# A bias row spread by a load, and column set-up behind the first tile's norm, in the opening of a one-layer hybrid decoder on eight cores

## The diff under test

The weight row's load becomes the first in ScalarE's queue, ahead of the constants. The row of ones for the spreading matmuls is no longer read from the constants but written by GpSimd into a tile that is unused until later (`C2s`). Only the weight row is spread by TensorE, and ScalarE copies it bank by bank, behind tile 0's norm scalars. The bias row is spread by a load from memory (1 MB written, the row read for each partition), put between the loads of tiles 0 and 1. The transposes of the column vectors and of the convolution state go behind tile 0's transposes, the copies that use them behind tile 1's norm on VectorE and behind tile 0's move on ScalarE.

```diff
+        one_row = C2s[0:1].rearrange("p h s -> p (h s)")
...
@@ ln0_T
                 if t == 0:
-                    e.wait_ge(bc_b, 1)
+                    e.wait_ge(bc_a, 4)
...
@@ tensor_program
-            e.wait_ge(ld_cst, 16)
-            e.wait_ge(ld_row, 32)
+            e.wait_ge(rows_one, 1)
+            e.wait_ge(ld_row, 16)
             for x in range(4):
-                ins = e.matmul(ps[:, 4 + x, :], lhsT=ones[0:1, :], rhs=lnrow[:, 512 * x:512 * (x + 1)], start=True, stop=True)
-            ins.then_inc(bc_t.sem)
-            e.wait_ge(bc_a, 1)
-            for x in range(4, 8):
-                ins = e.matmul(ps[:, x, :], lhsT=ones[0:1, :], rhs=lnrow[:, 512 * x:512 * (x + 1)], start=True, stop=True)
-            ins.then_inc(bc_t.sem)
-            e.wait_ge(ld_vec, 64)
-            e.transpose(out=ps[:, 1, 0:56], in_=vecs[0:56, :], identity=ident[:56, :56]).then_inc(vec_t)
-            e.wait_ge(ld_sc, 16)
-            for j in range(8):
-                ins = e.transpose(out=ps[:, 0, j * 32:(j + 1) * 32], in_=scin[:, j * 128:(j + 1) * 128], identity=ident[:32, :32])
-            ins.then_inc(sct_t)
+                e.matmul(ps[:, (4 + x) % 8, :], lhsT=one_row, rhs=lnrow[:, 512 * x:512 * (x + 1)], start=True, stop=True).then_inc(bc_t.sem)
             for t in range(NLN + 3):
                 if t < NLN:
                     ln0_T(t)
                 if t == 0:
+                    e.wait_ge(ld_vec, 64)
+                    e.transpose(out=ps[:, 1, 0:56], in_=vecs[0:56, :], identity=ident[:56, :56]).then_inc(vec_t)
+                    e.wait_ge(ld_sc, 16)
+                    for j in range(8):
+                        ins = e.transpose(out=ps[:, 0, j * 32:(j + 1) * 32], in_=scin[:, j * 128:(j + 1) * 128], identity=ident[:32, :32])
+                    ins.then_inc(sct_t)
                     e.wait_ge(sct_a, 1)
                     e.wait_ge(vec_c, 1)
...
@@ scalar_program
+            e.dma_start(out=lnrow[:, 0:2048], in_=ln0_g.rearrange("(o c) -> o c", o=1)).then_inc(ld_row, 16)
             e.dma_start(out=cst[:], in_=consts_d).then_inc(ld_cst, 16)
-            e.dma_start(out=lnrow[:, 0:2048], in_=ln0_g.rearrange("(o c) -> o c", o=1)).then_inc(ld_row, 16)
-            e.dma_start(out=lnrow[:, 2048:4096], in_=ln0_b.rearrange("(o c) -> o c", o=1)).then_inc(ld_row, 16)
...
-            e.wait_ge(bc_t.sem, bc_t.at["A"])
-            act(lnA, ps[:, 4:8, :].rearrange("p b c -> p (b c)"), AF.Copy).then_inc(bc_a)
             ln0_norm(0)
-            e.wait_ge(bc_t.sem, bc_t.at["B"])
-            act(lnB, ps[:, 4:8, :].rearrange("p b c -> p (b c)"), AF.Copy).then_inc(bc_b)
+            for x in range(4):
+                e.wait_ge(bc_t.sem, bc_t.at[x])
+                act(lnA[:, 512 * x:512 * (x + 1)], ps[:, 4 + x, :], AF.Copy).then_inc(bc_a)
             ln0_norm(1)
-            e.wait_ge(sct_t, 1)
-            act(scT.rearrange("p j s -> p (j s)"), ps[:, 0, 0:256], AF.Copy).then_inc(sct_a)
             for t in range(NLN + 4):
                 if t + 2 < NLN:
                     ln0_norm(t + 2)
                 if t < NLN:
                     ln0_evac(t)
+                if t == 0:
+                    e.wait_ge(sct_t, 1)
+                    act(scT.rearrange("p j s -> p (j s)"), ps[:, 0, 0:256], AF.Copy).then_inc(sct_a)
...
@@ vector_program (ln0_out waits for bc_a at 4 and for ld_bias in place of bc_b)
             ln0_stats(0)
+            e.wait_ge(ld_cst, 16)
+            e.tensor_copy(out=identb[:], in_=ident)
             ln0_stats(1)
+            ln0_out(0)
+            ln0_out(1)
             e.wait_ge(vec_t, 1)
             e.tensor_copy(out=bfr, in_=ps[:, 1, 0:8])
...
             e.tensor_copy(out=lp[:].rearrange("p r h -> p (r h)"), in_=ps[:, 1, 40:56]).then_inc(vec_c)
-            e.wait_ge(ld_cst, 16)
-            e.tensor_copy(out=identb[:], in_=ident)
             e.wait_ge(vec_c, 1)
             scalar(bfneg, bfr, -1.0, ALU.mult)
             tensor(oml, lp[:, 1, :], lp[:, 0, :], ALU.subtract).then_inc(lb_d)
-            ln0_out(0)
-            ln0_out(1)
...
@@ gpsimd_program
+            e.memset(one_row, 1.0).then_inc(rows_one)
             load_units(0, 2)
...
@@ sync_program
                 e.dma_start(out=xst[t % 3][:LN_ROWS[t]], in_=xsrc[t]).then_inc(ld_x[t % 3], 16)
+                if t == 0:
+                    e.dma_start(out=lnB, in_=ln0_b.partition_broadcast(128)).then_inc(ld_bias, 16)
```

More of the change, by code:

```diff
@@ L466, in build_nc @@
         f_t1 = sem("f_t1"); f_c1 = sem("f_c1"); f_t2 = sem("f_t2"); f_c2 = sem("f_c2"); st_c = sem("st_c")
-        ld_A = sem("ld_A"); ld_B = sem("ld_B"); ld_row = sem("ld_row"); bc_t = sig("bc_t", "AB"); bc_a = sem("bc_a"); bc_b = sem("bc_b"); ln_sc = sem("ln_sc")
+        ld_A = sem("ld_A"); ld_B = sem("ld_B"); ld_row = sem("ld_row"); rows_one = sem("rows_one"); bc_t = sig("bc_t", range(4)); bc_a = sem("bc_a"); ld_bias = sem("ld_bias"); ln_sc = sem("ln_sc")
         ld_r = [sem("ld_r%d" % i) for i in range(9)]
@@ L1197, in ln0_out @@
                 if t == 0:
-                    e.wait_ge(bc_a, 1)
+                    e.wait_ge(bc_a, 4)
                 fused(xst[t % 3][:R], xst[t % 3][:R], mv_[q][:R, 0:1], lnA[:R], ALU.subtract, ALU.mult).then_inc(ln_g.sem)
                 if t == 0:
-                    e.wait_ge(bc_b, 1)
+                    e.wait_ge(ld_bias, 16)
                 if t >= 2:
```

## What the kernel has to compute

```python
def _layernorm(x, g, b):
    xf = x.astype(jnp.float32)
    mu = jnp.mean(xf, axis=-1, keepdims=True)
    var = jnp.mean(jnp.square(xf - mu), axis=-1, keepdims=True)
    return ((xf - mu) * lax.rsqrt(var + LN_EPS) * g.astype(jnp.float32) + b.astype(jnp.float32)).astype(x.dtype)

    xp = _layernorm(jnp.concatenate([meta, x_prompt], axis=1), ln0_g, ln0_b)
    xs = _layernorm(x_sample, ln0_g, ln0_b)
    ...
    proj = x @ w_in
    cuts = np.cumsum([H_A * DK, H_A * DK, H_A * DV, H_A * DV, D_B, D_B]).tolist()
    q, zf, v, g, gate_b, gate_c, xin = jnp.split(proj, cuts, axis=-1)
```

## Where the time went without the edit

| | |
|---|---|
| median of 3 runs | 1925.69 us (1924.92 to 2160.03) |
| the profiled execution's own time | 1925.03 us |
| its span, slowest core | 1923.4 us (cores 1917.2 to 1923.4) |
| mean granted TensorE clock | 0.970 to 0.975 |
| TensorE matmuls, share of the span | 93% |
| VectorE | 48% |
| ScalarE | 21% |
| GpSimd | 12% |
| TensorE's share of the chain that ended last | 82% |

### One profiled run, no edit

One profiled execution on the slowest core, in us unless ns is written; L12 is line 12 of the kernel. 1 busy time (PEld: TensorE's weight loads), 2 busy tenths in 40 slices (PEclk: granted clock), 3 DMA queues, 4 the chain that ended last, 5 costly groups with the idle time before them and its releaser, 6 DMA issues.

```text
span 1923.4 us, 28259 instructions; the slowest of 8 cores (1917.2 to 1923.4 us)
## 1 busy us (share of the span) xinstructions
PE 1779.5 (93%) x10913; PEld 1010.0 (53%) x10913; DVE 931.6 (48%) x1384; ACT 401.7 (21%) x746; POOL 230.9 (12%) x172
## 2 busy tenths in 40 slices
PE   4899876999999997977999999999999999999984
PEld 2454543666666653435646464656565655556632
DVE  5993366544444439494053636351515243342169
ACT  1443453333333310035100000000000000000022
POOL 1000110111111110012600000000000000000025
PEclk9999988999999999988999999999999999999988
DMA  7731964788888789535468686866546456465423
GB/s 157 182 133 17 83 57 42 65 75 76 74 77 74 60 206 188 88 29 60 69 97 126 118 141 122 140 113 87 67 65 88 55 77 79 57 85 61 71 66 142
DMA packets 286123, 176.58 MB, mean 92 GB/s; under 512 B 142875, under 2 KB 275155, under 8 KB 280981
## 3 DMA queue, kind: packets, MB, share of 16 engines
q0 software_dynamic: 245504, 115.35, 53.1%
q1 hardware_dynamic: 40193, 59.01, 10.2%
q10 hardware_dynamic: 296, 0.41, 0.1%
HBM read 272.14 MB, written 17.97 MB: 151 GB/s over the span
## 4 chain that ended last, share of the span: by engine, by line
PE 82%; DVE 8%; issue 5%; ACT 2%; DMA 1%; DVEq 0%; ACTq 0%; POOLq 0%; SPq 0%
PE ps L719 18%; PE ps L801 17%; PE ps L804 17%; PE ps L841 15%; PE ps L535 6%; DVE arC L1178 3%; PE ps L760 2%; PE ps L702 2%; DVE arC L1170 2%; DVE arC L1213 1%; PE ps L653 1%; ACT arC L854 1%; DVE stn L1458 1%; PE ps L520 1%; DMA misc<-ln_b 1%
## 5 line engine op out<-in xcount | busy, mean ns | idle before, releaser
L719 PE MATMUL ps<-arB,slots 128*128 128x363 bf16 (+1 forms) x2304 | 377.7, 320 | 4.4 <-ACT arC L854 4.4
L1170 DVE TENSOR_TENSOR arA<-misc,ps 128x363 bf16<-128x363 f32 x132 | 70.4, 533 | 543.4 <-ACT misc L854 543.4
L719 PEld LDWEIGHTS ps<-arB,slots 128*128 128x128 bf16 x2304 | 222.9, 99 | 134.8 <-issue 15.8
L1170 DVE TENSOR_TENSOR arC<-arC,ps 128x512 f32<-128x512 f32 x320 | 217.9, 685 | 90.8 <-PE ps L841 65.4
L854 ACT ACTIVATE misc<-ps 128x363 f32<-128x363 f32 (+4 forms) x151 | 73.0, 483 | 866.6 <-PE ps L804 859.3
L841 PE MATMUL ps<-slots,arA 128*128 128x512 bf16 (+1 forms) x1008 | 232.8, 381 | 1.8 <-DVE arC L1170 0.8
L801 PE MATMUL ps<-arB,slots 128*128 128x363 bf16 (+1 forms) x1296 | 219.5, 324 | 10.0 <-ACT arB L854 10.0
L804 PE MATMUL ps<-arB,slots 128*128 128x363 bf16 (+1 forms) x1200 | 197.9, 318 | 0.0
L801 PEld LDWEIGHTS ps<-arB,slots 128*128 128x128 bf16 x1296 | 127.3, 99 | 88.5 <-issue 17.7
L841 PE MATMUL ps<-arA 128*128 128x512 bf16 (+1 forms) x576 | 143.3, 380 | 16.7 <-DMA slots<-w_down 10.0
L841 PEld LDWEIGHTS ps<-slots,arA 128*128 128x128 bf16 (+1 forms) x1008 | 92.2, 99 | 119.0 <-issue 17.5
(11 more groups left out here) (177 smaller groups left out, 1680.6 us busy)
## 6 DMA issues: line engine op xcount, KB each, us to landing
slots<-w_in POOLq DMA_DIRECT2D x55, 512.0 KB, 10.0
arC<-xo SPq DMA_DIRECT2D x16, 1024.0 KB, 8.5
slots<-w_down POOLq DMA_DIRECT2D x14, 1024.0 KB, 11.6
slots<-w_gate POOLq DMA_DIRECT2D x13, 1024.0 KB, 17.8
slots<-w_up POOLq DMA_DIRECT2D x12, 1024.0 KB, 13.0
arA<-w_up POOLq DMA_DIRECT2D x9, 1024.0 KB, 13.9
arC<-xp SPq DMA_DIRECT2D x8, 1024.0 KB, 8.1
arA<-w_gate POOLq DMA_DIRECT2D x8, 1024.0 KB, 19.0
```

The costliest lines, as they stand in the source:

```text
L719: ins = e.matmul(ps[:, gi, 0:c1 - c0], lhsT=wv[:, k, :], rhs=xnT[:, k, c0:c1], start=(k == 0), stop=(k == KC - 1))
L1170: return e.tensor_tensor(out=out, in0=in0, in1=in1, op=op)
```

## A guess before measuring

Bound by serial preparation of the norm's two rows until the 28th microsecond, by TensorE from 59.74; multiply 11.6 us earlier, less 0.9 of copies and 1 to 3 of late transfer: 9 saved, 1916.7 us, range 1911.5 to 1922.5.

## On the chip

Run time stayed within half a per cent, down by 0.31%.

The changed kernel takes 1920.79 us (median of 8 runs) beside 1926.0 for the kernel before (8 runs). The ratio of after to before is 0.9969, 95% interval 0.9956 to 0.9982, so 6.0 us of 1926 are saved (3.5 to 8.5). Executions in which one die was slowed down are left out of all ratios here, and where a median over all runs lies above what its ratio says, they are the reason. The profiled execution has a span of 1920.4 us, cores from 1910.4 to 1920.4, beside 1923.4, cores from 1917.2 to 1923.4.

What follows compares the result with a forecast made beforehand.

Steps and rivals of the forecast that it cites:

- the lead: Before the fourth weight piece is needed: 10.7 us left of the 11.6 us earlier multiply, after about 0.9 us of column copies.
- The serial opening goes: Input norm's opening: second spread, its copy and bias row's load leave the chain; VectorE's first multiply starts 11.6 us earlier.
- 4 were allowed for the megabyte: Tile 1's load: the bias megabyte ahead in the queue costs some 4 us, so tile 1's statistics end near 16.7.
- 0.9 us of column copies: Between tile 1 and tile 2's statistics: copies moved there take about 0.9 us, leaving 10.7 us of the gain.
- What starts the first stage earlier moves its end: From 59.74 us TensorE alone bounds the first stage, so an earlier start moves its end; later stages wait for it.
- The transfers give some back: Last early weight piece, issued some 12 us earlier, shares engines with bias load and tiles: 1 to 3 us late.
- unfavourable case: Last early weight piece lands near 68.5; TensorE waits a microsecond, then runs at lower clock for 2 to 3: 1929 us.

## Looking back

### Why the prediction was right, but for the size of its terms

The forecast was 1916.7 us, 9 us saved, in a range of 1911.5 to 1922.5. Measured: 1920.79, and 6.0 us saved by the ratio (0.9969, 0.9956 to 0.9982). The range holds it and the mechanism was the one forecast. The second stage, whose start the forecast moved by 9 us, moved by 5.3 on average over the eight cores: 1.3 us of the difference is the lead, which was 9.4 us just before the fourth weight piece was needed in place of 10.7, and 2.4 us is what was given back behind it, 4.1 us in place of 1.7.

- **The serial opening goes.** Forecast: the weight row spread and ready by 15.8 (its terms add up to 15.7), VectorE's first multiply with it at 16.7, 11.6 us earlier, once tile 1's statistics are done behind a megabyte of bias. Measured: ready at 11.7 on the slowest core, since TensorE could begin with the weight row at 3.86, and the first multiply at 17.0 to 18.6 on the eight cores (mean 17.9, 9.7 us earlier), held by tile 1's load. The mechanism was right; tile 1's statistics began 5.4 us later than before on average (14.9 and 9.5) where 4 were allowed for the megabyte. The 0.9 us of column copies between tile 1 and tile 2 took 0.8 on the slowest core.
- **What starts the first stage earlier moves its end.** Right, and shown by the kernel in which TensorE spreads the bias row again and everything else of the change stays: its first multiply was 11.1 us earlier than before the change, and with the weight piece in time on seven of its cores, the second stage began 10.1 us earlier and the time fell by 10.6 us (ratio 0.9945). From the second stage on the cores need as long as before, 1728 to 1729 us.
- **The transfers give some back.** This is the term furthest off: 1 to 3 us were forecast for the last of the four weight pieces of the input projection (`w_in`) that this stage needs being late. It was late on all eight cores, by 1.0 to 4.9 us, mean 3.0, and on the two slowest cores, which set the time, by 3.8 and 4.5. On core 7 the matmuls and transposes behind the wait ran at a granted clock of 0.50 (1.2 GHz) and took 3.57 and 1.89 us where 1.89 and 1.07 had done; the forecast allowed for that only in its unfavourable case. So core 7, the slowest, 10.2 us ahead just before the piece was needed, was 4.8 us ahead behind the 8 matmuls that use it, and 3.6 us at the second stage. The forecast had also read from the slowest core alone that the piece was needed 3.9 us after it landed; in the kernel before, that margin was 1.7 to 5.0 us on the eight cores, 3.1 on average.

The main cause of the measured outcome: the change takes about ten microseconds of serial work off the opening, and loading the spread bias row, a megabyte, costs about five of them back. With the early start the DMA engines are full until the fourth weight piece has landed (share 1.04 of 16 engines from 2 to 60 us, 0.87 from 2 to 63 before), at 228 GB/s a megabyte is 4.6 us, and TensorE waits for that piece. With the bias row spread by TensorE in place of the load, the piece landed at 53.9 in place of 59.1 and the kernel was 4.6 us faster; with a second megabyte loaded it landed at 63.6 and the kernel was as slow as before the change (ratio 0.9999). Asking for the piece 7.7 us earlier, with the same bytes, moved its landing by 0.4 us and the time by nothing that could be measured (ratio 0.9970).

The unfavourable case of the forecast, the piece landing near 68.5 and 1929 us in all, did not come: even with two megabytes it landed at 64.9 at the latest. That case had counted the bytes as if the loads still began as late as before; they began earlier and filled a stretch in which the engines had been mostly idle (DMA share from 28 to 38 us 0.27 before, 1.07 after, each on its slowest core).

### What to carry to other kernels

When serial work is taken off the start of a stage, look which transfer the stage needs next and whether the DMA engines have slack until then: here a stretch at 0.87 of its capacity became one at 1.04, and from there on each megabyte was worth 5 us. A row spread by a load moves 128 times its bytes; 7 us of matmuls on an engine that has nothing else to do yet were cheaper, because the consumer was busy until they were done (on six cores of eight; on the others it waited 0.8 us). With the engines full, a megabyte less ahead of the needed transfer helped here (ratio 0.9945 in place of 0.9969), and an earlier request did not (0.9970). And look which wait ends last once the first is gone: without the megabyte tile 1 had landed by 10.3 us at the latest, but its statistics stood behind a cast of constants that had to wait until 12.4 to 14.1.

### What the runs showed of the hardware

- A row of 8 KB that is first in its queue had landed when TensorE started at 3.86 (the weight row after the change). The bias row before the change, third in that queue behind 232.5 KB of constants and the weight row, landed at 9.13.
- The cost of a wait of TensorE depends on what its clock does behind it. A wait of 3.84 us was followed by a granted clock of 0.50 and 8 matmuls in 3.57 us; one of 0.92 us, with the bias row spread by TensorE, by 8 matmuls in 1.89. Wait and matmuls together took 7.4 and 2.8 us for the same work. In the changed kernel the waits of 1.0 to 1.9 us on three cores were followed by 1.89 us for these matmuls, the one of 2.5 by 2.59, and those of 3.4 to 4.9 on four cores by 3.49 to 3.57.
- The eight cores run the same program and ask for the same pieces within 1.6 us of one another (25.4 to 27.0), yet the fourth piece took from 30.9 to 34.3 us, and their second stages began up to 6.5 us apart (182.5 to 189.1), where they had been 3.2 us apart before. The slowest core sets the time, so part of a gain in a stretch full of transfers is lost to that spread.
